# Silu-gate matmuls of the attention branch woven into the per-sequence cache loop, with a narrower TensorE fence

## The chip, the cores and the metric

The kernel runs as one program on the 8 cores of one Trainium2 chip, four cores to a die. Each core has its own TensorE (PE: matmuls, with weight loads as instructions of their own), VectorE (DVE), ScalarE (ACT), GpSimd (POOL) and SyncE (SP), and 16 DMA engines; the engines run their own instruction streams and meet at semaphores. The metric is the device time in microseconds (us) of the slowest core.

## The reference

One layer with three parallel branches over the same normalised input, merged by sigmoid gates. What matters here is the attention branch, once with a prompt memory shared by a sequence, once with a cached memory of 256 tokens for each of 128 sample sequences:

```
h     = rmsnorm(x)
proj  = h @ w_in                      # ..., aq, a_silu, gate_logits
s     = einsum('nlhd,nmhd->nhlm', aq, mk) * 256 ** -0.5
ao    = einsum('nhlm,nmhd->nlhd', softmax(s), mv)
pC    = (ao * silu(a_silu)) @ w_attn_out
...
merged = gt0 * pA + gt1 * pB + gt2 * pC
y      = x + merged @ w_out           # then rmsnorm
```

pA is a convolution branch (depthwise convolution, LayerNorm, silu, times a silu gate), pB a gated linear recurrence. D_MODEL is 2048, the attention width 1024 (4 heads of 256). Each core has 1024 prompt tokens and 16 sample sequences of 8 tokens, so 1152 token columns.

## The kernel before, in words

Activations are kept transposed: hT holds the 2048 channels in 16 chunks of 128 partitions by 1184 columns, of which the last 1152 are the core's tokens. A projection of 128 output channels for a block of 384 columns is a group of 16 matmuls of 128x384 (mm_group, L149), accumulated in one PSUM bank. Three column blocks (tb) cover the 1152 tokens. Weights come by DMA from the POOL queue and are cast from float32 to bf16 on the way: wload_big (L337) fills one of two buffers of 2048x512, wload_sm (L348) one of the four half-size buffers that lie in the same memory. All engines' instructions are written through one replay function (L210), so nearly all rows of the profile carry line 216, and a stage is told by the names of its PSUM tiles.

The recorder (class KB) turns the reads and writes of every operation into semaphore waits (_waits, L89). Order on an engine is the order in which the Python program records the operations. soft_barrier (L193) notes a snapshot of all counts, and every buffer object (Buf) that is made after it carries that snapshot: the first instruction that touches such a buffer waits for all that was recorded before the soft barrier. ps (L262) allocates a PSUM tile and first records pe_fence (L199), a wait of TensorE for every ACT, DVE and POOL operation recorded so far.

The stages in order are: recurrence over the preceding prompt half (p_ppf and others), recurrence branch (p_mpf, p_hpg, ...), convolution branch (p_cpv, p_cpc, then the LayerNorm over blocks and its gate p_csg), attention branch, merge (p_mpg gates, p_mpp projections) and output projection (p_ypy). In the convolution branch the LayerNorm loop (L798 to L805) uses SBUF tiles alone, 24 rounds of two DVE operations and one Silu on ACT; after it the two p_csg tiles are allocated (L806), and 24 groups of 16 matmuls follow (L811 to L821), each with a Silu on ACT and a multiply on DVE.

The attention branch consists of:

- the memory projections (p_apk, p_apkt) and the query projection (p_apq, 24 groups of 16 matmuls, weights by two wload_big);
- the prompt attention (L904 to L926: p_asc, p_aden, p_anum);
- the sample loop (L948 to L961), 16 rounds. Round n issues the loads of the sequence's keys and values on the POOL queue (two buffers each, so those of round n+2 wait for the reads of round n), transposes the keys with 16 PE transposes into p_skt, copies one half on ACT and then the other on DVE, computes the scores p_sscs (16 small matmuls), takes Exp on ACT, and computes p_snum (16 small matmuls) from the values. After the rounds come the sum p_sden, a reciprocal and 8 multiplies into ao (L962 to L967);
- the gate stage (L970 to L987): 24 groups of 16 matmuls into p_asg (8 channel chunks c by 3 column blocks tb), each with a Silu on ACT and a multiply of a piece of ao on DVE.

On PSUM, the sample loop's tiles take 7 of 8 banks: p_skt two, p_sscs two, p_snum two, p_sden one.

Of the kernel before, what the change touches and what calls it, by code (L numbers as in the profile page):

```python
# [6 lines left out]
F32 = mybir.dt.float32  # L7
BF16 = mybir.dt.bfloat16
AF = mybir.ActivationFunctionType
ALU = mybir.AluOpType  # L10
AX = mybir.AxisListType

P = 128
# [54 lines left out]
class KB:  # L68

    def __init__(self, nc):  # L70
        _EPOCH[0] = 0
        _SNAP.clear()
        self.nc = nc
        self.nsem = 0
        self.E = {}
        for n in ("pe", "act", "dve", "pool", "sp"):
            self.E[n] = EngRec(n, self.new_sem("e_" + n), n)
        self.dsems = []

    def new_sem(self, name):  # L80
        self.nsem += 1
# [44 lines left out]
    def op(self, e, fn, reads, writes, signal=True, **kw):  # L126
        E = self.E[e]
        ws = self._waits(e, reads, writes)
        if signal:
            E.count += 1  # L130
            tok = Tok(E.sem, E.count, e)
            E.ops.append((ws, fn, kw, (E.sem, 1)))
            self._commit(tok, reads, writes)
            return tok
        E.ops.append((ws, fn, kw, None))
        return None
# [62 lines left out]
    def pe_fence(self):  # L199
        E = self.E["pe"]  # L200
        ws = []
        for e2 in ("act", "dve", "pool"):
            E2 = self.E[e2]
            if E2.count > 0 and E.waited.get(e2, 0) < E2.count:
                E.waited[e2] = E2.count
                ws.append((E2.sem, E2.count))
        if ws:
            E.ops.append((ws, None, None, None))

# [11 lines left out]
def build_program(phases=("all",)):  # L221
# [45 lines left out]
    with ES:  # L267
# [562 lines left out]
        if ALL or "attn" in phases or alvl < 9:  # L830
            RA = Region(149 * KIB, 200 * KIB)
            RS2 = Region(14 * KIB, 26 * KIB)
            with contextlib.ExitStack() as st:
                memT = RS2.alloc((P, KC, 256), BF16)
                memTB = Buf()
                mark0 = RA.p
                with contextlib.ExitStack() as s1:
                  if alvl >= 1:
# [90 lines left out]
                with contextlib.ExitStack() as s2:  # L929
                  if alvl >= 5:  # L930
                    Kn = [RA.alloc((P, 2, 1024), BF16) for i in range(2)]
                    Vn = [RA.alloc((P, 2, 1024), BF16) for i in range(2)]
                    KTn = [RA.alloc((P, 8, 256), BF16) for i in range(2)]
                    KnB, VnB, KTnB = [Buf(), Buf()], [Buf(), Buf()], [Buf(), Buf()]
                    KnS, VnS = [kb.dsem(), kb.dsem()], [kb.dsem(), kb.dsem()]
                    ETs = RA.alloc((P, 2, NSEQ, 4, LS), BF16)
                    ETsB = Buf()
                    rds = RA.alloc((P, NSEQ, 4, LS), F32)
                    rdsB = Buf()
                    pkt2 = [ps(s2, "skt%d" % i, (P, 8, 256), BF16) for i in range(1)]  # L940
                    pkt2B = [Buf()]
                    scs = [ps(s2, "sscs%d" % i, (P, 512), F32) for i in range(2)]
                    scsB = [Buf(), Buf()]
                    nums = ps(s2, "snum", (P, 8, P), F32)
                    numsB = Buf()
                    dens = ps(s2, "sden", (P, 512), F32)
                    densB = Buf()
                    for n_ in range(NSEQ):  # L948
                        s = n_ % 2
                        kb.dma("pool", KnS[s], Kn[s], kc_d[n_].rearrange("(mt p) f -> p mt f", p=P), [], [KnB[s]])  # L950
                        kb.dma("pool", VnS[s], Vn[s], vc_d[n_].rearrange("(mt p) f -> p mt f", p=P), [], [VnB[s]])
                        kb.transposes([(pkt2[0][:, ch, mt * P:(mt + 1) * P], Kn[s][:, mt, ch * P:(ch + 1) * P], ident_bf) for ch in range(8) for mt in range(2)], [KnB[s], identB], [pkt2B[0]])
                        kb.op("act", "activation", [pkt2B[0]], [KTnB[s]], out=KTn[s][:, 0:4, :], in_=pkt2[0][:, 0:4, :], func=AF.Copy)
                        kb.op("dve", "tensor_copy", [pkt2B[0]], [KTnB[s]], out=KTn[s][:, 4:8, :], in_=pkt2[0][:, 4:8, :])
                        for h in range(4):
                            for mt in range(2):
                                kb.mm_group(scs[s][:, (mt * 4 + h) * LS:(mt * 4 + h + 1) * LS], [(KTn[s][:, 2 * h + dc, mt * P:(mt + 1) * P], qTa[:, 2 * h + dc, TP + n_ * LS:TP + (n_ + 1) * LS]) for dc in range(2)], [KTnB[s], qTaB], [scsB[s]])
                        kb.op("act", "activation", [scsB[s]], [ETsB], out=ETs[:, :, n_, :, :].rearrange("p m h t -> p m (h t)"), in_=scs[s][:, 0:64].rearrange("p (m x) -> p m x", m=2), func=AF.Exp, scale=SC)
                        for h in range(4):
                            for dc in range(2):  # L960
                                kb.mm_group(nums[:, 2 * h + dc, n_ * LS:(n_ + 1) * LS], [(Vn[s][:, mt, (2 * h + dc) * P:(2 * h + dc + 1) * P], ETs[:, mt, n_, h, :]) for mt in range(2)], [VnB[s], ETsB], [numsB])  # L961
                    kb.mm_group(dens[:], [(ones_bf, ETs[:, mt].rearrange("p n h t -> p (n h t)")) for mt in range(2)], [onesB, ETsB], [densB])  # L962
                    kb.op("dve", "reciprocal", [densB], [rdsB], out=rds.rearrange("p n h t -> p (n h t)"), in_=dens[:])
                    for h in range(4):
                        for dc in range(2):
                            kb.op("dve", "tensor_tensor", [numsB, rdsB], [aoB], out=ao[:, 2 * h + dc, TP:T].rearrange("p (n t) -> p n t", t=LS),
                                  in0=nums[:, 2 * h + dc, :].rearrange("p (n t) -> p n t", t=LS), in1=rds[:, :, h, :], op=ALU.mult)  # L967
                kb.soft_barrier()
                RA.p = mark0
                with contextlib.ExitStack() as s2:  # L970
                  if alvl >= 6:
# [5 lines left out]
                    for cb in range(2):  # L977
                        wg, wgB = wload_big(w_in_d[:, 8192 + cb * 512:8192 + (cb + 1) * 512], KC, 512)
                        for ci in range(4):
                            c = cb * 4 + ci  # L980
                            for tb in range(3):
                                s = cnt % 2
                                cnt += 1
                                c0 = tb * 384
                                kb.mm_group(pg[s][:, 0:384], [(wg[:, k, ci * P:(ci + 1) * P], hT[:, k, TAIL + c0:TAIL + c0 + 384]) for k in range(KC)], [hTB] + wgB, [pgB[s]])
                                kb.op("act", "activation", [pgB[s]], [slB[s]], out=sl[s], in_=pg[s][:, 0:384], func=AF.Silu)
                                kb.op("dve", "tensor_tensor", [aoB, slB[s]], [aoB], out=ao[:, c, c0:c0 + 384], in0=ao[:, c, c0:c0 + 384], in1=sl[s], op=ALU.mult)  # L987
# [207 lines left out]
```

How the kernel before makes its waits and increments, by code:

```python
    def replay(self, eng, e):  # L210
        for ws, fn, kw, inc in self.E[e].ops:
            for s, v in ws:
                eng.wait_ge(s, v)
            if fn is None:
                continue
            ins = getattr(eng, fn)(**kw)
            if inc is not None:
                ins.then_inc(inc[0], inc[1])
```

## Time and profile before

| what | value |
|---|---|
| the two timed runs | 2698.33 and 2870.34 us, median 2784.34 us |
| the profiled execution | 2694.21 us |
| its span on the slowest core (core 3) | 2692.6 us (all cores: 2661.3 to 2692.6 us) |
| PE matmul, busy | 1850.1 us (69%) |
| DVE, busy | 732.0 us (27%) |
| ACT, busy | 681.5 us (25%), with 113 table loads, 145.0 us |
| POOL, busy | 140.7 us (5%) |
| mean granted TensorE clock, core 3 | 0.826 |
| chain that ended last | PE 54%, DMA 19%, DVE 12%, ACT 9%, issue 5% |

The span runs from the first to the last instruction of one core. The granted clock is a share of 2.4 GHz: 1.00 is 2.4 GHz and 0.50 is 1.2 GHz. An engine's busy share is a mean over stages with different limits, so the views by stretch of time, below, say more about the stage that the diff touches.

### The profile page before, as it was taken

What the parts mean: (1) busy time and instruction counts of PE and PEld (TensorE: products, weight loads), DVE (VectorE), ACT (ScalarE), POOL (GpSimd) and SP (SyncE); (2) the same over time, 40 slices, a digit from 0 to 9 for tenths busy, and PEclk for the clock granted to TensorE, in tenths of its full rate; (3) what the DMA queues carried; (4) which work ended last, traced back from release to release, by engine and by line L of the source; (5) the groups of instructions that cost most, each with busy time, mean ns of one, the idle gap of its engine ahead of it and who ended that gap; (6) DMA issues with size and microseconds to landing.
All of it is one profiled execution on the core that took longest, in us unless ns stands there. A gap on an engine that the chain in (4) does not pass through costs nothing.

```text
span 2692.6 us, 30753 instructions; the slowest of 8 cores (2661.3 to 2692.6 us)
## 1 busy us (share of the span) xinstructions
PE 1850.1 (69%) x11092; PEld 1041.5 (39%) x11092; DVE 732.0 (27%) x1311; ACT 681.5 (25%) x1254; POOL 140.7 (5%) x170
## 2 busy tenths in 40 slices
PE   2737358661095720796676577944899999999985
PEld 1313234331043410453332343424556666666432
DVE  3332543332133332011223410141122222222114
ACT  3444534552045530211011310212111111111003
POOL 0000000001000000000000000012000000000000
PEclk9968669775598755798888788965999999999998
DMA  8030354105513033842000059059555444555753
GB/s 202 1 49 14 77 127 55 16 1 110 99 17 53 9 73 91 126 65 49 0 0 1 1 102 148 1 92 167 79 71 70 64 62 65 71 71 71 172 110 140
DMA packets 221424, 187.91 MB, mean 70 GB/s; under 512 B 20924, under 2 KB 206396, under 8 KB 216380
## 3 DMA queue, kind: packets, MB, share of 16 engines
q0 software_dynamic: 178528, 121.64, 32.9%
q1 hardware_dynamic: 42748, 64.30, 7.4%
q8 instruction: 91, 1.49, 0.2%
q14 instruction: 57, 0.47, 0.1%
HBM read 286.46 MB, written 22.54 MB: 115 GB/s over the span
## 4 chain that ended last, share of the span: by engine, by line
PE 54%; DMA 19%; DVE 12%; ACT 9%; issue 5%; SPq 0%; DVEq 0%; POOL 0%; ACTq 0%; POOLq 0%
PE p_mpg L216 14%; DVE arena L216 12%; PE p_mpp L216 7%; DMA arena<-w_in 7%; ACT arena L216 6%; PE p_cpc L216 5%; DMA arena<-shgrn 4%; PE p_ypy L216 4%; PE p_hpg L216 3%; ACT L216 3%; DMA arena<-kc 3%; PE p_cpg L216 2%; PE p_apq L216 2%; PE p_csg L216 2%; PE p_asg L216 2%
## 5 line engine op out<-in xcount | busy, mean ns | idle before, releaser
L216 PE MATMUL p_mpg<-arena 128*128 128x384 bf16 x2304 | 398.0, 326 | 1.4 <-DVE arena L216 1.4
L216 ACT ACTIVATE arena<-arena 128x128 bf16<-128x128 f32 (+11 forms) x619 | 270.2, 470 | 433.3 <-DVE arena L216 246.3
L216 PEld LDWEIGHTS p_mpg<-arena 128*128 128x128 bf16 x2304 | 225.4, 98 | 150.6 <-issue 1.8
L216 PE MATMUL p_mpp<-arena 128*128 128x384 bf16 x1152 | 210.8, 326 | 0.0
L216 DVE TENSOR_TENSOR arena<-arena 128x384 bf16<-128x384 bf16 (+8 forms) x274 | 165.7, 611 | 157.6 <-ACT arena L216 120.5
L216 ACT ACTIVATE arena<-p_mpg,arena 128x384 f32<-128x384 f32 x144 | 83.7, 581 | 473.2 <-PE p_mpg L216 473.2
L216 ACT ACT_TABLE_LOAD x113 | 145.0, 1283 | 213.0 <-PE p_ppf L216 52.0
L216 DVE TENSOR_TENSOR arena<-p_mpp,arena 128x384 f32<-128x384 f32 x144 | 80.3, 557 | 419.2 <-PE p_mpp L216 413.4
L216 PE MATMUL p_cpc<-arena 128*128 128x512 bf16 (+1 forms) x744 | 142.1, 352 | 51.0 <-DVE arena L216 51.0
L216 PEld LDWEIGHTS p_mpp<-arena 128*128 128x128 bf16 x1152 | 112.7, 98 | 74.5
L216 PE MATMUL p_ypy<-arena 128*128 128x512 bf16 x576 | 127.8, 384 | 15.2 <-DMA arena<-w_out 10.5
L216 POOL DMA_DIRECT2D arena<-w_in x54 | 61.9, 1149 | 1344.3 <-PE p_mpg L216 465.9
L216 PE MATMUL p_mpf<-arena 128*128 128x384 bf16 x384 | 82.4, 379 | 54.5 <-DMA arena<-w_in 51.5
L216 PE MATMUL p_pu<-arena 64*128 64x128 bf16 (+1 forms) x256 | 26.0, 270 | 135.3 <-DVE arena L216 135.3
L216 DVE TENSOR_SCALAR arena<-arena 128x384 f32<-128x384 f32 (+4 forms) x61 | 43.1, 707 | 272.2 <-ACT arena L216 272.2
L216 DVE SCALAR_TENSOR_TENSOR arena<-arena,p_pu 128x128 f32<-128x128 f32 x256 | 78.7, 343 | 134.2 <-DMA arena<-shgrn 120.8
L216 PEld LDWEIGHTS p_cpc<-arena 128*128 128x128 bf16 x744 | 68.0, 101 | 120.5 <-issue 71.6
L216 PE MATMUL p_hpg<-arena 128*128 128x384 bf16 x384 | 89.7, 409 | 1.7 <-ACT arena L216 1.7
L216 PE MATMUL p_csg<-arena 128*128 128x384 bf16 x384 | 64.7, 333 | 37.1 <-ACT arena L216 37.1
L216 PEld LDWEIGHTS p_ypy<-arena 128*128 128x128 bf16 x576 | 56.4, 99 | 86.4 <-issue 21.4
L216 PE MATMUL p_ppf<-arena 128*128 128x512 bf16 x256 | 61.9, 398 | 39.3 <-DMA arena<-w_in 35.5
L216 PEld LDWEIGHTS p_mpf<-arena 128*128 128x128 bf16 x384 | 41.9, 111 | 89.8 <-issue 71.6
(123 smaller groups left out, 1915.2 us busy)
## 6 DMA issues: line engine op xcount, KB each, us to landing
arena<-w_in POOLq DMA_DIRECT2D x40, 1024.0 KB, 9.2
arena<-w_in POOLq DMA_DIRECT2D x14, 2048.0 KB, 22.7
arena<-x SPq DMA_DIRECT2D x18, 1024.0 KB, 12.0
y<-arena SPq DMA_DIRECT2D x9, 1024.0 KB, 4.9
arena<-xprev SPq DMA_DIRECT2D x8, 1024.0 KB, 9.3
arena<-shgrn SPq DMA_DIRECT2D x32, 256.0 KB, 3.0
hgrn_s<-arena SPq DMA_DIRECT2D x32, 256.0 KB, 2.4
arena<-w_mem_kv POOLq DMA_DIRECT2D x4, 2048.0 KB, 20.8
```

The lines of the kernel that those rows point to most:

```text
L216: ins = getattr(eng, fn)(**kw)
```

## The change

Sixteen of the 24 gate groups of the attention branch (column blocks 0 and 1 of each of the 8 chunks) are recorded in the sample loop, one at the start of each round ahead of the round's key and value loads. Each is 16 matmuls of 128x384 into a new PSUM tile (one buffer, the eighth bank), a Silu on ACT into one of two small SBUF tiles, and a multiply of ao on DVE. The weights of each half of the chunks are loaded by wload_big at rounds 0 and 8. The gate stage after the loop keeps the 8 groups of column block 2, and loads both weight blocks (again).

Separately, op notes for each engine the count of its last operation that has a PSUM operand, and pe_fence waits for that count in place of the count of all operations.

```diff
--- before.py
+++ after.py
@@ -76,6 +76,7 @@
         for n in ("pe", "act", "dve", "pool", "sp"):
             self.E[n] = EngRec(n, self.new_sem("e_" + n), n)
         self.dsems = []
+        self.last_psum = {}
 
     def new_sem(self, name):
         self.nsem += 1
@@ -128,6 +129,10 @@
         ws = self._waits(e, reads, writes)
         if signal:
             E.count += 1
+            for v in kw.values():
+                if hasattr(v, "space") and str(v.space) == "PSUM":
+                    self.last_psum[e] = E.count
+                    break
             tok = Tok(E.sem, E.count, e)
             E.ops.append((ws, fn, kw, (E.sem, 1)))
             self._commit(tok, reads, writes)
@@ -201,9 +206,10 @@
         ws = []
         for e2 in ("act", "dve", "pool"):
             E2 = self.E[e2]
-            if E2.count > 0 and E.waited.get(e2, 0) < E2.count:
-                E.waited[e2] = E2.count
-                ws.append((E2.sem, E2.count))
+            c2 = self.last_psum.get(e2, 0)
+            if c2 > 0 and E.waited.get(e2, 0) < c2:
+                E.waited[e2] = c2
+                ws.append((E2.sem, c2))
         if ws:
             E.ops.append((ws, None, None, None))
 
@@ -833,6 +839,7 @@
             with contextlib.ExitStack() as st:
                 memT = RS2.alloc((P, KC, 256), BF16)
                 memTB = Buf()
+                RS2b = Region(RS2.p, 26 * KIB)
                 mark0 = RA.p
                 with contextlib.ExitStack() as s1:
                   if alvl >= 1:
@@ -945,8 +952,30 @@
                     numsB = Buf()
                     dens = ps(s2, "sden", (P, 512), F32)
                     densB = Buf()
+                    pgf = ps(s2, "asgf", (P, 512), F32)
+                    pgfB = Buf()
+                    slf = [RS2b.alloc((P, 384), BF16) for i in range(2)]
+                    slfB = [Buf(), Buf()]
+                    asil_w = {}
+
+                    def mk_asil(c, tb, idx):
+                        def f_():
+                            cb_ = c // 4
+                            if cb_ not in asil_w:
+                                asil_w[cb_] = wload_big(w_in_d[:, 8192 + cb_ * 512:8192 + (cb_ + 1) * 512], KC, 512)
+                            wg_, wgB_ = asil_w[cb_]
+                            ci = c % 4
+                            c0 = tb * 384
+                            sf = idx % 2
+                            kb.mm_group(pgf[:, 0:384], [(wg_[:, k, ci * P:(ci + 1) * P], hT[:, k, TAIL + c0:TAIL + c0 + 384]) for k in range(KC)], [hTB] + wgB_, [pgfB])
+                            kb.op("act", "activation", [pgfB], [slfB[sf]], out=slf[sf], in_=pgf[:, 0:384], func=AF.Silu)
+                            kb.op("dve", "tensor_tensor", [aoB, slfB[sf]], [aoB], out=ao[:, c, c0:c0 + 384], in0=ao[:, c, c0:c0 + 384], in1=slf[sf], op=ALU.mult)
+                        return f_
+                    asil_jobs = [mk_asil(c, tb, c * 2 + tb) for c in range(8) for tb in range(2)]
                     for n_ in range(NSEQ):
                         s = n_ % 2
+                        if asil_jobs:
+                            asil_jobs.pop(0)()
                         kb.dma("pool", KnS[s], Kn[s], kc_d[n_].rearrange("(mt p) f -> p mt f", p=P), [], [KnB[s]])
                         kb.dma("pool", VnS[s], Vn[s], vc_d[n_].rearrange("(mt p) f -> p mt f", p=P), [], [VnB[s]])
                         kb.transposes([(pkt2[0][:, ch, mt * P:(mt + 1) * P], Kn[s][:, mt, ch * P:(ch + 1) * P], ident_bf) for ch in range(8) for mt in range(2)], [KnB[s], identB], [pkt2B[0]])
@@ -959,6 +988,8 @@
                         for h in range(4):
                             for dc in range(2):
                                 kb.mm_group(nums[:, 2 * h + dc, n_ * LS:(n_ + 1) * LS], [(Vn[s][:, mt, (2 * h + dc) * P:(2 * h + dc + 1) * P], ETs[:, mt, n_, h, :]) for mt in range(2)], [VnB[s], ETsB], [numsB])
+                    while asil_jobs:
+                        asil_jobs.pop(0)()
                     kb.mm_group(dens[:], [(ones_bf, ETs[:, mt].rearrange("p n h t -> p (n h t)")) for mt in range(2)], [onesB, ETsB], [densB])
                     kb.op("dve", "reciprocal", [densB], [rdsB], out=rds.rearrange("p n h t -> p (n h t)"), in_=dens[:])
                     for h in range(4):
@@ -978,7 +1009,7 @@
                         wg, wgB = wload_big(w_in_d[:, 8192 + cb * 512:8192 + (cb + 1) * 512], KC, 512)
                         for ci in range(4):
                             c = cb * 4 + ci
-                            for tb in range(3):
+                            for tb in range(2, 3):
                                 s = cnt % 2
                                 cnt += 1
                                 c0 = tb * 384
```

## Rows read from the trace of the kernel before

**Rows 1.** Stretches: window, length, each engine's busy us and count, clock, DMA share, GB/s.

```profile
892.00:904.00 12.00, 9.44 (x56) 5.02 (x55) 4.05 (x13) 7.07 (x15) 0.00 (x0) 0.78 0.01 2
...
1820.00:1840.00 20.00, 9.54 (x160) 8.48 (x160) 2.59 (x4) 3.75 (x6) 4.21 (x6) 0.50 1.08 169
1894.00:1960.00 66.00, 64.38 (x385) 38.17 (x386) 8.59 (x24) 13.07 (x25) 2.20 (x3) 0.97 0.35 53
```

**Rows 2.** Timeline, entry of the sample loop: start, length, engine, operation, idle before.

```profile
1776.01 1.49 DVE L216 TENSOR_TENSOR arena<-p_anum,arena 128x512 bf16<-128x512 f32 x2
1778.42 0.70 POOL L216 DMA_DIRECT2D arena<-kc  x1 [116.21 <-DVE arena L216]
...
1784.19 1.86 PE L216 MATMUL p_skt<-arena 128*128 128x128 bf16 x16 [10.53 <-DMA arena<-kc]
```

**Rows 3.** Timeline, one round of the sample loop (n = 1).

```profile
1790.89 1.87 PE L216 MATMUL p_skt<-arena 128*128 128x128 bf16 x16 [1.07 <-DMA arena<-kc]
1792.86 1.02 ACT L216 ACTIVATE arena<-p_skt 128x1024 bf16<-128x1024 bf16 x1 [3.74 <-PE p_skt L216]
1793.31 0.70 POOL L216 DMA_DIRECT2D arena<-kc  x1 [2.23 <-PE p_skt L216]
1793.98 0.69 DVE L216 COPY arena<-p_skt 128x1024 bf16<-128x1024 bf16 x1 [5.91 <-ACT arena L216]
...
1794.82 0.57 PE L216 MATMUL p_sscs<-arena 128*128 128x8 bf16 x16 [2.06 <-DVE arena L216]
1795.54 0.22 ACT L216 ACTIVATE arena<-p_sscs 128x64 bf16<-128x64 f32 x1 [1.66 <-PE p_sscs L216]
...
1795.91 0.57 PE L216 MATMUL p_snum<-arena 128*128 128x8 bf16 x16 [0.52 <-ACT arena L216]
```

**Rows 4.** Timeline, end of the sample loop and start of the gate stage.

```profile
1885.31 0.57 PE L216 MATMUL p_snum<-arena 128*128 128x8 bf16 x16 [0.80 <-ACT arena L216]
...
1890.39 3.06 DVE L216 TENSOR_TENSOR arena<-p_snum,arena 128x128 bf16<-128x128 f32 x8
...
1894.21 11.00 PE L216 MATMUL p_asg<-arena 128*128 128x384 bf16 x56 [7.46 <-DMA arena<-w_in]
...
1899.12 1.28 ACT L216 ACT_TABLE_LOAD   x1 [13.96 <-PE p_asg L216]
1900.42 0.49 ACT L216 ACTIVATE arena<-p_asg 128x384 bf16<-128x384 f32 x1
```

**Rows 5.** DMA issues from 1730 to 1960: median us to landing last.

```profile
arena<-kc POOLq DMA_DIRECT2D x16, 512.0 KB, 10.2
...
arena<-w_in POOLq DMA_DIRECT2D x2, 2048.0 KB, 24.8
arena<-w_in POOLq DMA_DIRECT2D x2, 1024.0 KB, 9.2
```

**Rows 6.** Chain of waits: start, length, what; gate bursts of three stages.

```profile
901.66 6.66 PE p_hpg L216 x32
913.08 7.76 PE p_hpg L216 x32
...
1894.21 64.31 PE p_asg L216 x384
...
1963.98 2.60 PE p_mpg L216 x16
```

**Rows 7.** Timeline, LayerNorm loop and start of the convolution gate stage.

```profile
1473.80 0.22 PE L216 MATMUL p_cpst<-arena 128*128 128x128 bf16 x1 [0.18 <-issue]
...
1510.10 0.71 ACT L216 ACTIVATE arena<-arena 128x384 bf16<-128x384 f32 x1 [0.42 <-DVE arena L216]
1511.16 19.01 PE L216 MATMUL p_csg<-arena 128*128 128x384 bf16 x103 [37.14 <-ACT arena L216]
```

**Rows 8.** Timeline, a table load in the recurrence stage and the activation behind it.

```profile
866.75 1.28 ACT L216 ACT_TABLE_LOAD   x1
868.04 0.49 ACT L216 ACTIVATE arena<-p_mpf 128x384 f32<-128x384 f32 x1
```

## The prediction, as made before the changed kernel ran

> **What bounds the kernel now.** I read the stretches of the attention branch first, then the timeline of one round of its sample loop, then the ends of the loop, then every place where a PSUM tile is allocated. In the stretches [rows 1] the reader is to see two different limits side by side. In the sample loop (1820 to 1840) the DMA engines are full (share 1.08, 169 GB/s), PE is busy 9.54 of 20 us and its granted clock is 0.50, 1.2 GHz. In the gate stage (1894 to 1960) PE is busy 64.38 of 66 us at 0.97, nearly always 2.4 GHz, and the DMA share is 0.35. So the change moves PE work from a stage where PE sets the time into one where DMA does.
>
> The rounds of the loop take 6.38 us (p_snum of round 1 starts at 1795.91, that of round 15 at 1885.31 [rows 3, 4], 14 rounds apart): the first p_skt starts at 1784.19, the last p_snum at 1885.31 and ends 0.57 later [rows 2, 4], so the loop from the first transposes to the end is 101.7 us. Within round 1 [rows 3] the chain is in series: transposes at 1790.89, ACT copy at 1792.86, DVE copy at 1793.98, scores at 1794.82, Exp at 1795.54, p_snum at 1795.91, done at 1796.48. That is 5.6 us, so only some 0.8 us of a 6.4 us round are left in which PE waits for keys (that round: 1.07 us [rows 3]). PE's idle time in the loop is therefore mostly not a wait for DMA: it lies inside the chain, between transposes and scores and between scores and p_snum, and the gate group is put ahead of the chain, not into these holes.
>
> **The change part by part.** (1) *The gate stage shrinks.* 24 groups take 64.31 us, and a group at full clock is 2.60 us [rows 6]. The 8 that stay still pay the slow start, so 16 x 2.60 = 41.6 us go. The 7.46 us in which PE waited for the gate weights [rows 4] end nearly where they did: DVE's last multiply into ao ends at 1893.45 (1890.39 + 3.06) and the soft barrier holds PE until then. Gain 0.5 us.
>
> (2) *The convolution gate's fence.* After the last convolution matmuls (1473.80) PE stands idle for 37.14 us, until ACT has ended the last LayerNorm activation at 1510.81 [rows 7]. The narrow fence lets it run at once, but only as far as there are PSUM tiles: two groups. The Silu that frees the first stands behind the 24 LayerNorm activations on ACT, so group 2 starts at about 1510.8 + 0.1 + 0.49 + 0.1 = 1511.5, where group 0 had started at 1511.16, and with the same slow start. Gain 2 x 2.60 - 0.3 = 4.9 us. At every other allocation the first group writes a Buf made after a soft barrier, whose snapshot covers all engines anyway, or reads what the last operations wrote; I cost them at nothing. If AP objects told no PSUM space, the fences would vanish altogether, and this gain would be the same.
>
> (3) *Sixteen groups enter the loop.* Group 0 needs the snapshot only (DVE done at 1777.5 [rows 2]) and runs while the first keys are on their way until 1784.19: 5.2 us at most in a gap of 6.5, free. The other 15 stand at the head of a round. A group costs 2.60 us at full clock and 5.2 at half. Which holds is read from the recurrence stage, where bursts of 32 such matmuls alternate with work in small pieces, as they would here: they take 6.66 and 7.76 us by turns [rows 6], in a stretch with a clock of 0.78 [rows 1]. All at half clock would be 10.4 us; so they run for 2.9 and 5.1 us at half before the clock rises. A single group under the same start is (5.2 + 2.9)/2 = 4.05 or (5.2 + 5.1)/2 = 5.15 us. I take 4.6, the mean, and keep 2.60 and 5.2 as ends.
>
> (4) *Two ACT table loads a round.* Silu and Exp lie in different tables: after the loop's Exps the first Silu is preceded by a load of 1.28 us, which begins only when the matmuls it waits for are done (1899.12, Silu at 1900.42 [rows 4]). So each Exp comes 1.30 us later after the scores, in the chain. The load ahead of Silu runs beside the transposes: Silu is done 1.3 + 0.5 + 0.1 = 1.9 us after the group, and the ACT copy starts 1.97 us after the transposes start [rows 3]. Nothing is added there, but nothing is gained if the transposes run faster at the higher clock either. Bounds of this term a round: 0 (the load placed ahead of the wait) and 2.6 us (both loads twice as long in effect). The Trainium skill (ScalarE: Activation LUTs, What ACT_TABLE_LOAD costs) puts a switch of sets at 2.66 us, a load and a drain of about 1.38 us. In this trace the activation follows a load after 1.29 us (866.75 to 868.04 [rows 8]), so no drain shows; by the page's figure the sum below would be some 44 us higher (1.38 x 2 x 16, an estimate).
>
> A round becomes 4.6 + 5.6 + 1.3 = 11.5 us, against 6.38. From the first transposes to the end: 15 x 11.5 + 6.9 = 179.4 us, 77.7 more than 101.7. What is late next is PE's own queue: transposes wait behind the gate group though their keys are there, and POOL's load of the keys of round n+2 behind the transposes. That load lands in 10.2 us [rows 5], and two rounds are now 23 us, so the keys never end a wait again.
>
> (5) *DMA and queues.* Four wload_big in place of two, each 2048 KB, 24.8 us to landing [rows 5]. On POOL the first stands ahead of the loop's key loads, and waits only for readers of its buffer in the query projection, long before 1777. The second, issued with round 8's, needs nothing newer than that projection, so it starts when POOL is past the values of round 7, two rounds (23 us) before its group; the bound is 0 to 3 us, I take 0. The third and fourth follow the values of round 15 and have two rounds and the 7.5 us tail. With 6.4 us of key and value traffic in an 11.5 us round there is room. The merge's first weights now find only 4 groups (10.4 us) between the release of their buffers and the merge, for a load of half the size of the gate's, so of at most half the 24.8 us; cost 0 to 3 us, taken as 0. The 16 Silu (0.49 us [rows 4]) and DVE multiplies move with their groups and lie beside PE.
>
> The sum: -41.6 - 0.5 - 4.9 + 77.7 = +30.7 us. On the profiled execution of 2694.2 us (span 2692.6) this is 2725 us, 1.1% slower. The lower of the two runs shown (2698) stands beside that execution; the other, 2870, lifts the median of 2784, and I forecast against the former.
>
> **The rivals.** *The clock stays up.* If gates and transposes hold the granted clock at 1.00, a group is 2.60 us, a round 9.5, the loop 149.4 us: +47.7 - 47.0 = +1, 2695 us. For it: PE would be busy 60% of a round. Against: the small pieces after the transposes (5 us with two matmul bursts of 0.57) are like those that follow the recurrence's bursts, and there each burst starts slow again.
>
> *The table switch costs its full price twice a round (the slower side).* Place: ACT's queue in the loop. If a switch takes two loads' length, 2.6 us, the Exp comes 2.6 us late and the Silu holds back the ACT copy by 1.2 us more. That is 1.3 + 1.2 = 2.5 us a round over the forecast, 16 x 2.5 = 40 us, +71, or 2765 us. It passes 2% once a round grows by over 6.6 us in all, that is 1.5 above my 5.1. Against: [rows 8]. The skill's rule named above is of this kind, and by its figure the time is 2769.
>
> *The loop's DMA still hides the groups.* Rounds stay at 6.4 us and the whole gain of 47 us is kept: 2647 us, 1.7% faster. For it: DMA share 1.08. Against: 5.6 us of chain plus even 2.60 of a group is 8.2, over 6.38. With the loads off the chain and full clock it would be 2694 + 15 x 1.8 + 0 - 47, about 2675 us.
>
> *The fence part does nothing.* Then 4.9 us are missing: 2730, inside the forecast.
>
> **How the numbers follow.** The forecast case (groups of 4.05 to 5.2 us, one load in the chain, small waits for weights) spans -8 to +9 for the clock and 0 to +6 for the loads: 2715 to 2740. Chance 0.66. Clock up or mostly up, 2690 to 2715: 0.15. Table switches dearer, 2745 to 2770: 0.12. DMA or the chain hides more, 2647 to 2690: 0.05. Something else 0.02. The range 2690 to 2762 leaves out the fourth case and the upper part of the third. Two per cent, about what a measurement of this kernel can tell from no change, is 54 us, so slower by more needs 2748: most of the third case and some of what else, 0.14. Faster by more than 2% (under 2640) has no case in the sum: 0.02. Within: 0.84.
>
> **What would show it.** In the changed profile: p_sscs to Exp 2.0 us instead of 0.72, with a table load between; two loads a round, 145 in all; rounds of 11.5 us from p_skt to p_skt; gate bursts of 16 in 4.0 to 5.2 us, clock in the loop 0.5 to 0.7, DMA share down to about 0.6, no wait of p_skt for keys after the first; 8 groups in p_asg in some 23 us; p_csg starting near 1474 with two groups, and a wait for ACT before the third. Groups of 2.60 us would prove the clock wrong; an ACT copy later than 2.0 us after the transposes' start, the table term; transposes that wait for keys, that DMA bounds the loop still.

## The result, and the profile after

The changed kernel is 1.0% slower: the ratio of its time to that of the kernel before is 1.0104, 95% interval 1.0084 to 1.0124 (median 2729.7 us of 11 runs against 2704.85 us of 10). Some executions of either kernel take some per cent longer, with a lower granted clock on the cores of one die or both; they stand in these medians and in the first median of 2784 us, and are left out of every ratio here and below. The profiled execution took 2723.58 us, 29.4 us over the 2694.21 of before; the prediction was 2725.

Where these 29 us come from, by the first and last start of each tile's matmuls in the two traces:

| stretch | before, us | after, us | difference |
|---|---|---|---|
| start to the last p_cpst (unchanged code) | 1473.8 | 1479.5 | +5.7 |
| last p_cpst to last p_csg (fence) | 101.7 | 97.4 | -4.3 |
| last p_csg to first p_skt (same code) | 208.7 | 205.4 | -3.3 |
| first p_skt to last p_snum (sample loop) | 101.5 | 174.4 | +72.9 |
| last p_snum to first p_asg | 8.5 | 7.9 | -0.6 |
| gate stage, to the first p_mpg | 65.7 | 24.9 | -40.8 |
| merge and output projection, to the last p_ypy | 704.3 | 703.5 | -0.8 |

The stretches that the change touches (fence, sample loop, the 0.6 us behind it, gate stage) make 27.2 us together; the other 2.2 us come from code that is the same in both kernels.

The page after has a higher granted clock in the slices of the loop (the 27th to 29th of 40 stand at 7, in a stage that stood at 0.50 [rows 1]), and 145 table loads where there were 113:

```profile
PEclk9969668775598855897888888977799999999998
...
L222 ACT ACT_TABLE_LOAD x145 | 186.0, 1283 | 329.5 <-PE p_asgf L222 91.3
```

By stretch (window, length, each engine's busy us and count, clock, DMA share, GB/s), the loop and the gate stage after:

```profile
1782.30:1956.70 174.40, 101.25 (x1007) 63.65 (x1008) 16.44 (x31) 65.45 (x78) 23.10 (x31) 0.75 0.76 121
1964.60:1989.40 24.80, 23.57 (x128) 13.25 (x128) 2.87 (x8) 5.21 (x9) 2.65 (x3) 0.89 0.46 62
```

Against [rows 1] DMA in the loop falls from a share of 1.08 to 0.76 and the clock rises from 0.50 only to 0.75. Neither DMA nor PE is full: the chain within a round sets the time. The timeline after shows one round (n = 1), the rows that answer to [rows 3], with the gate group and two table loads in it:

```profile
1788.54 0.57 PE L222 MATMUL p_snum<-arena 128*128 128x8 bf16 x16 [1.74 <-ACT arena L222]
1788.97 4.48 PE L222 MATMUL p_asgf<-arena 128*128 128x384 bf16 x16
...
1793.29 1.06 PE L222 MATMUL p_skt<-arena 128*128 128x128 bf16 x16
...
1793.53 1.28 ACT L222 ACT_TABLE_LOAD   x1 [5.13 <-PE p_asgf L222]
1794.83 0.49 ACT L222 ACTIVATE arena<-p_asgf 128x384 bf16<-128x384 f32 x1
...
1795.21 1.02 ACT L222 ACTIVATE arena<-p_skt 128x1024 bf16<-128x1024 bf16 x1
...
1796.33 0.69 DVE L222 COPY arena<-p_skt 128x1024 bf16<-128x1024 bf16 x1 [0.55 <-ACT arena L222]
...
1797.17 0.54 PE L222 MATMUL p_sscs<-arena 128*128 128x8 bf16 x16 [2.83 <-DVE arena L222]
...
1797.85 1.28 ACT L222 ACT_TABLE_LOAD   x1 [1.62 <-PE p_sscs L222]
1799.14 0.23 ACT L222 ACTIVATE arena<-p_sscs 128x64 bf16<-128x64 f32 x1
...
1799.51 0.57 PE L222 MATMUL p_snum<-arena 128*128 128x8 bf16 x16 [1.80 <-ACT arena L222]
...
1799.94 4.12 PE L222 MATMUL p_asgf<-arena 128*128 128x384 bf16 x16
```

The reader is to see four things. The transposes at 1793.29 carry no wait for keys any more. The group (p_asgf) took 4.48 us. The Exp starts at 1799.14, 1.97 us after the scores, where it was 0.72 [rows 3], with the table load between. And the ACT copy starts at 1795.21 although the transposes, which now take 1.06 instead of 1.87 us, were done at 1794.35: ACT was busy with the Silu and its table load until then. The round takes 10.97 us from group to group.

The chain of waits (start, length, what) has the groups of 16 in the loop; three of the fifteen:

```profile
1800.08 3.99 PE p_asgf L222 x16
1810.74 5.15 PE p_asgf L222 x16
...
1822.58 4.68 PE p_asgf L222 x16
```

Keys and values land sooner than before, in 5.8 and 6.3 us against 10.2 [rows 5] and 9.6, and the four weight loads of 2048 KB in 15.1; DMA issues from 1690 to 1990:

```profile
arena<-w_in POOLq DMA_DIRECT2D x4, 2048.0 KB, 15.1
arena<-kc POOLq DMA_DIRECT2D x16, 512.0 KB, 5.8
```

The convolution gate after (answers to [rows 7]): two groups run at once, then PE waits 31.22 us for ACT.

```profile
1480.40 5.36 PE L222 MATMUL p_csg<-arena 128*128 128x384 bf16 x32 [0.72 <-DVE arena L222]
...
1516.37 0.85 ACT L222 ACTIVATE arena<-p_csg 128x384 bf16<-128x384 f32 x2
...
1516.98 5.28 PE L222 MATMUL p_csg<-arena 128*128 128x384 bf16 x16 [31.22 <-ACT arena L222]
```

### The profile page after: what moved, and what is told of

It reads as the page before. It is cut to its first block, busy times and chain, and to the rows that moved or that the text cites. A ratio compares the mean times of both kernels' runs of the same rounds, so it can differ in the third digit from the quotient of the medians.

```text
span 2722.0 us, 30759 instructions; the slowest of 8 cores (2689.7 to 2722.0 us)
## 1 busy us (share of the span) xinstructions
PE 1864.1 (68%) x11092; PEld 1039.3 (38%) x11092; DVE 732.3 (27%) x1311; ACT 720.7 (26%) x1286; POOL 142.9 (5%) x172
## 4 chain that ended last, share of the span: by engine, by line
PE 55%; DMA 15%; DVE 12%; ACT 11%; issue 5%; SPq 1%; DVEq 0%; ACTq 0%; POOL 0%; POOLq 0%
PE p_mpg L222 14%; DVE arena L222 12%; ACT arena L222 7%; PE p_mpp L222 7%; PE p_cpc L222 5%; DMA arena<-w_in 5%; ACT L222 4%; DMA arena<-shgrn 4%; PE p_ypy L222 3%; PE p_hpg L222 3%; PE p_asgf L222 2%; PE p_cpg L222 2%; PE p_apq L222 2%; PE p_mpv L222 2%; PE p_cpv L222 2%
## 5 line engine op out<-in xcount | busy, mean ns | idle before, releaser
L222 PE MATMUL p_ypy<-arena 128*128 128x512 bf16 x576 | 126.9, 382 | 15.2 <-DMA arena<-w_out 10.2
L222 PE MATMUL p_asgf<-arena 128*128 128x384 bf16 x256 | 73.8, 472 | 4.6 <-DVE arena L222 4.6
```

The costliest lines, as they stand in the source:

```text
L222: ins = getattr(eng, fn)(**kw)
```

## The experiments

All ratios are to the kernel before, timed on the same chip. "Loop" is the stretch from the first start of p_skt to the last start of p_snum, as above.

| kernel | ratio | 95% interval | loop, us | clock in it |
|---|---|---|---|---|
| changed kernel | 1.0104 | 1.0084 to 1.0124 | 174.4 | 0.75 |
| e1_fence_only | 0.9971 | 0.9949 to 0.9994 | 100.8 | 0.50 |
| e2_loop_only | 1.0110 | 1.0077 to 1.0143 | 174.6 | 0.75 |
| e3_copy_for_silu | 1.0004 | 0.9977 to 1.0030 | 148.0 | 0.71 |
| e4_pairs | 0.9996 | 0.9973 to 1.0019 | 145.1 | 0.69 |
| e5_silu_late | 0.9972 | 0.9953 to 0.9991 | 147.9 | 0.71 |
| e6_in_hole | 0.9917 | 0.9886 to 0.9948 | 126.9 | 0.82 |
| e7_hole_silu_in | 0.9966 | 0.9948 to 0.9984 | 144.0 | 0.82 |
| e8_weights_early | 0.9826 | 0.9797 to 0.9856 | 102.4 | 0.88 |
| e9_early_silu_in | 0.9903 | 0.9864 to 0.9942 | 111.5 | 0.93 |
| e10_all_in_loop | 0.9758 | 0.9731 to 0.9785 | 102.9 | 0.95 |

### The two parts apart

The fence alone: the kernel before with

```diff
+            for v in kw.values():
+                if hasattr(v, "space") and str(v.space) == "PSUM":
+                    self.last_psum[e] = E.count
...
+            c2 = self.last_psum.get(e2, 0)
```

> The fence part alone. My theory: p_csg starts some 30 us earlier with two groups, then waits for ACT; from the last p_cpst to the last p_csg 97.4 us as in the changed kernel, against 101.7 before, so 4 to 5 us less in all (ratio to the kernel before 0.998), and nothing at any other allocation. Rival: the narrow fence also frees PE elsewhere (the stretch from the end of p_csg to the start of p_asc was 3.8 us shorter in the changed kernel): then 8 to 9 us less, ratio 0.997.

Measured: 0.9971 (0.9949 to 0.9994), from the last p_cpst to the last p_csg 96.6 us. In its timeline:

```profile
1476.14 0.22 PE L222 MATMUL p_cpst<-arena 128*128 128x128 bf16 x1 [0.18 <-issue]
...
1477.07 6.92 PE L222 MATMUL p_csg<-arena 128*128 128x384 bf16 x32 [0.72 <-DVE arena L222]
...
1513.66 6.58 PE L222 MATMUL p_csg<-arena 128*128 128x384 bf16 x27 [29.67 <-ACT arena L222]
```

The interval holds both expectations (0.998 and 0.997), so the ratio does not choose; the traces speak against the rival. A gain of 5.1 us (101.7 to 96.6) lies where it was expected, and every other kernel with the narrow fence has much the same (96.6 to 97.4). The profiled execution is 7.7 us shorter in all, and the stretch from p_csg to p_asc, in which the rival saw a gain, is 4.9 us shorter. But that stretch took 153.1 to 159.5 us in the ten kernels with the narrow fence, and 155.4 (e2) and 158.0 (the kernel before) in the two with the wide one: the two ranges overlap, so no effect of the fence can be told there from scatter. What scatters was not isolated.

The loop alone: the changed kernel with the wide fence.

```diff
-            for v in kw.values():
-                if hasattr(v, "space") and str(v.space) == "PSUM":
-                    self.last_psum[e] = E.count
-                    break
+            self.last_psum[e] = E.count
```

> The loop part alone, the fence as wide as before. My theory: the sample loop goes from 101.5 to about 174 us, the gate stage from 65.7 to 25, +33 us in all, ratio 1.012. Rival: the two parts help each other (for example through the state of the clock), and the loop part alone costs less than 28 or more than 38 us.

Measured: 1.0110 (1.0077 to 1.0143), 101.7 us from p_cpst to p_csg as before, 174.6 us in the loop, 25.0 in the gate stage. The interval of the ratio, some 21 to 39 us, is too wide to exclude the rival (under 28 or over 38 us). The stretches do it: loop and gate stage are as long with the wide fence (174.6 and 25.0 us) as with the narrow one (174.4 and 24.9), so the parts do not help each other.

### The table loads

```diff
-kb.op("act", "activation", [pgfB], [slfB[sf]], ..., func=AF.Silu)
+kb.op("act", "activation", [pgfB], [slfB[sf]], ..., func=AF.Copy)
```

> The changed kernel with Copy in place of Silu for the 16 groups in the loop (the silu of those gates is left out), so that no table load is left in the loop. My theory: each round loses the load in front of Exp (1.3 us) and about 0.5 us in which the Silu with its own load holds back the ACT copy when the transposes ran at the higher clock: 16 x 1.3 + 15 x 0.5 = 28 us less than the changed kernel, ratio to the kernel before about 1.000, rounds of 9.4 us. Rival: a switch costs its full double price on the path: 40 us less. Rival: the loads lie beside other work and the round is gate group plus matmuls: 0 to 5 us less.

Measured: 1.0004 (0.9977 to 1.0030), loop 148.0 us, that is 26.4 less. From its timeline, one round:

```profile
1804.97 1.06 PE L222 MATMUL p_skt<-arena 128*128 128x128 bf16 x16
...
1805.29 0.49 ACT L222 ACTIVATE arena<-p_asgf 128x384 bf16<-128x384 f32 x1 [4.71 <-PE p_asgf L222]
...
1806.18 1.02 ACT L222 ACTIVATE arena<-p_skt 128x1024 bf16<-128x1024 bf16 x1 [0.40 <-PE p_skt L222]
...
1808.14 0.54 PE L222 MATMUL p_sscs<-arena 128*128 128x8 bf16 x16 [2.11 <-DVE arena L222]
...
1808.84 0.22 ACT L222 ACTIVATE arena<-p_sscs 128x64 bf16<-128x64 f32 x1 [1.63 <-PE p_sscs L222]
```

Scores to Exp is 0.70 us again, and the ACT copy starts 1.21 us after the transposes instead of 1.92. Over all rounds the two traces give the terms: Exp comes 1.28 us sooner behind the scores in each of 16 rounds, some 20 us; the ACT copy comes 0.6 us sooner on the mean (1.21 to 1.61 us behind the transposes' start, against 1.92 to 2.03), 9 us; and the groups took 0.2 us more each (mean 4.71 against 4.49, at a clock of 0.71 against 0.75), which takes 3 us back. These terms make about 26 of the 26.4 us. Both rivals fall: a double price would have given 40, a hidden one nothing.

The same with the computation whole: the groups' sums are copied raw by DVE, and Silu runs after the loop.

```diff
-kb.op("act", "activation", [pgfB], [slfB[sf]], out=slf[sf], ..., func=AF.Silu)
-kb.op("dve", "tensor_tensor", [aoB, slfB[sf]], [aoB], out=ao[...], ...)
+kb.op("dve", "tensor_copy", [pgfB], [rawB[idx]], out=raw[:, idx, :], in_=pgf[:, 0:384])
...
+# in the gate stage, two of the 16 behind each of the 8 groups
+kb.op("act", "activation", [rawB[i_]], [rawB[i_]], ..., func=AF.Silu)
+kb.op("dve", "tensor_tensor", [aoB, rawB[i_]], [aoB], ...)
```

> The changed kernel with the gate groups where they are, but their result copied raw by DVE into 12 KB of SBUF, and Silu and the multiply of those 16 done after the loop beside the 8 groups of the gate stage. The computation is whole. My theory: the same gain as taking Silu out of the loop, 28 us less than the changed kernel (ratio to the kernel before 1.000), rounds of 9.4 us. Rival: the saving comes back after the loop, because 24 Silus and 24 multiplies must now fit beside 23 us of matmuls: then 5 us or less is gained.

Measured: 0.9972 (0.9953 to 0.9991), loop 147.9 us, gate stage 25.5 us against 24.9. The saving did not come back.

### The clock and the bursts

```diff
-                        if asil_jobs:
-                            asil_jobs.pop(0)()
+                        if asil_jobs and n_ % 2 == 0:
+                            asil_jobs.pop(0)()
+                            asil_jobs.pop(0)()
```

> The changed kernel with two gate groups at the head of every second round, none in the others (second PSUM tile: the bank of p_sden). Same work. My theory: a burst of 32 matmuls takes 6.6 to 7.8 us for two groups, against 2 x 4.5, and only every second round has table loads and a late Exp; the odd rounds fall to 5.6 to 6.4 us. Two rounds take 7.2 + 6.7 + 6.0 = 20 us against 22.4: 8 x 2.4 = 19 us less than the changed kernel, ratio to the kernel before 1.003. Rival (PE's matmul count alone sets the cost, clock and tables do not matter): same time as the changed kernel, 1.010.

Measured: 0.9996 (0.9973 to 1.0019), loop 145.1 us, 29.3 less than the changed kernel where 19 were expected. The second group of a pair stands in p_sden's PSUM bank, so its rows carry that name. From its timeline, one pair of rounds:

```profile
1806.43 5.28 PE L222 MATMUL p_asgf<-arena 128*128 128x384 bf16 x16
...
1811.50 2.85 PE L222 MATMUL p_sden<-arena 128*128 128x384 bf16 x16
...
1820.13 1.87 PE L222 MATMUL p_skt<-arena 128*128 128x128 bf16 x16
...
1825.62 4.28 PE L222 MATMUL p_asgf<-arena 128*128 128x384 bf16 x16
```

The second group of the pair takes 2.85 us right behind the first, which takes 5.07 to the second's start, and the pair of rounds takes 19.2 us. The same matmuls and the same loads of weights cost 29 us less in another order, though one group now waited 4.5 us for its weights (w_in), so the count of matmuls does not set the cost. The experiment does not part clock from tables: it halves the table loads too, and e3 prices sixteen rounds of them at 26 us, so some half of the 29 may be theirs.

### The place in the round

The late Silus of e5 stay, and the group goes from the head of the round to the place between transposes and scores, where PE waited for the copies. Against e5 nothing but this place is different (the diff, shortened, is against the changed kernel).

```diff
-                        if asil_jobs:
-                            asil_jobs.pop(0)()
                         kb.dma("pool", KnS[s], ...)
                         kb.dma("pool", VnS[s], ...)
                         kb.transposes(...)
+                        ev = asil_jobs.pop(0)()      # 16 matmuls
                         kb.op("act", "activation", [pkt2B[0]], [KTnB[s]], ...)
                         kb.op("dve", "tensor_copy", [pkt2B[0]], [KTnB[s]], ...)
+                        ev()                         # raw copy by DVE
```

> As the one with late Silus, and the gate group recorded between the transposes and the scores of its round, where PE waits 2.1 us for the copies. My theory: rounds of 6.4 us (if the clock then stays up: DMA sets the round again) to 8.1 us (if it falls in each round), so the loop takes 102 to 130 us against 174, 44 to 72 us less than the changed kernel, ratio to the kernel before 0.984 to 0.994. Rival: DMA of keys, values and 2 more weight blocks is the bound as soon as the chain is short, 16.8 MB + 8.4 MB at 170 GB/s: the loop with what follows can't get under 125 us.

Measured: 0.9917 (0.9886 to 0.9948), loop 126.9 us, 21.0 less than e5, and the granted clock in it rose from 0.71 to 0.82. The timeline shows rounds of 5 us, shorter than the key traffic can feed for long, and the list of waits shows what fills the rest:

```profile
1805.00 1.05 PE L222 MATMUL p_skt<-arena 128*128 128x128 bf16 x16
...
1805.89 2.76 PE L222 MATMUL p_asgf<-arena 128*128 128x384 bf16 x16
...
1808.49 0.54 PE L222 MATMUL p_sscs<-arena 128*128 128x8 bf16 x16
...
1810.23 1.05 PE L222 MATMUL p_skt<-arena 128*128 128x128 bf16 x16
```

```profile
PE p_asgf L222 <- DMA arena<-w_in: 27.7, 2, 14.0
PE p_skt L222 <- DMA arena<-kc: 19.0, 8, 10.8
```

I had not foreseen the 27.7 us for w_in: with the group recorded after the round's key and value loads, its weights stand behind them on POOL, in rounds 0 and 8. The stretch of its loop shows what stands behind both waits:

```profile
1777.90:1904.80 126.90, 82.31 (x1024) 58.81 (x1026) 19.99 (x32) 19.98 (x32) 23.05 (x31) 0.82 1.06 165
```

DMA is full again, at a share of 1.06, and 126.9 us at 165 GB/s are 20.9 MB. The loop before moved 16.8 MB (101.5 us at 166 GB/s), the keys and values alone; the difference is two weight blocks of 2048 KB. So the recorded rival, by which the weights' traffic keeps the loop from getting under 125 us, is not excluded by this run: the loop is as long as DMA needs for keys, values and two blocks. The table loads at this place:

```diff
+                        kb.op("act", "activation", [scsB[s]], [ETsB], ..., func=AF.Exp, scale=SC)
+                        ev()                         # Silu and multiply, behind Exp
```

> The gate group between transposes and scores, with Silu kept in the loop, after Exp: the table load ahead of Exp is in the chain, the one ahead of Silu is not. My theory: 1.3 us a round more than with late Silus, 16 to 21 us, but still 20 to 45 us less than the changed kernel, ratio to the kernel before 0.993 to 1.002. Rival (the tables set the whole loss): no better than the changed kernel, 1.010.

Measured: 0.9966 (0.9948 to 0.9984), loop 144.0 us, 17.1 more than with late Silus. Then both versions with the weights ahead:

```diff
+                    for cb_ in range(2):
+                        asil_w[cb_] = wload_big(w_in_d[:, 8192 + cb_ * 512:8192 + (cb_ + 1) * 512], KC, 512)
                     for n_ in range(NSEQ):
```

> The gate group between transposes and scores, late Silus, and both gate weight blocks requested ahead of the loop. In the version before this one the profile showed rounds of 5 us at full clock but p_asgf waiting 13.7 us for w_in in round 0 and again some 10 us in round 8, because the load stood behind the keys and values in the POOL queue. My theory: those waits are the whole rest, and DMA of keys and values then sets the round at 6.4 us as before the change: loop 102 to 107 us against 126.9, ratio to the kernel before 0.982 to 0.985. Rival: 4 MB more of weights simply take DMA time wherever they stand, and the loop stays over 115 us.

Measured: 0.9826 (0.9797 to 0.9856), loop 102.4 us, as long as the loop before with no gate group in it (101.5). The stretch of the loop in this kernel, and its waits:

```profile
1781.00:1883.40 102.40, 83.10 (x1023) 60.09 (x1024) 19.99 (x32) 20.00 (x32) 21.79 (x30) 0.88 1.07 166
```

```profile
PE p_skt L222 <- DMA arena<-kc: 22.0, 10, 11.5
```

DMA has a share of 1.07 and 166 GB/s, nearly as in [rows 1], and PE waits for keys again. The rival, a loop of over 115 us, falls. The 24.5 us against e6 are not the queue's order alone: both blocks are now issued at 1698.42 and 1729.61, ahead of the loop, and the DMA share from 1735 to 1760 is 0.37 where it was 0.00 in the kernel before. The blocks take their DMA time where DMA stood idle, and the loop is left with its own 17 MB (102.4 us at 166 GB/s).

> As above, but Silu kept in the loop behind Exp, with two table loads a round. My theory: the chain of a round is 1.1 to 1.9 (transposes) + 2.6 to 4.4 (group) + 0.5 + 0.15 + 1.3 (table) + 0.7 + 0.5 = 6.9 to 9; seen 6.7 to 8.4 in the version with late weights. So 108 to 125 us for the loop, some 10 to 20 us over the version without table loads, ratio 0.986 to 0.992. Rival: the round is bound by DMA at 6.4 us either way and the tables cost nothing here.

Measured: 0.9903 (0.9864 to 0.9942), loop 111.5 us, 9.1 more than e8, just under my 10 to 20. The rival, tables that cost nothing here, falls. They are cheaper than the 17.1 us of e7: most rounds take 6.74 us, where the keys alone allow 6.4, so a part of each load lies in time in which PE would wait for keys.

### A version better than both

All 24 groups in the loop, a second one between Exp and p_snum in odd rounds (every other group stands in p_sden's bank, and its rows carry that name); no gate stage; 3 Silus recorded ahead of the merge's soft barrier, 21 behind it. The last two lines of the diff are in words.

```diff
-asil_jobs = [mk_asil(c, tb, c * 2 + tb) for c in range(8) for tb in range(2)]
+asil_jobs = [mk_asil(c, tb, c * 3 + tb) for c in range(8) for tb in range(3)]
...
                         kb.op("act", "activation", [scsB[s]], [ETsB], ..., func=AF.Exp, scale=SC)
+                        if n_ % 2 == 1:
+                            asil_jobs.pop(0)()()
...
-# gate stage
+for i_ in range(24): Silu of raw[i_], multiply into ao
```

> All 24 gate groups in the loop (one between transposes and scores in each round, a second between Exp and p_snum in every odd round), results kept raw in 18 KB, 3 Silus before the merge and 21 beside its first groups; no gate stage and no second load of the weights. My theory: an odd round needs 1.1 + 2.7 + 0.5 + 2.7 + 0.5 = 7.6 us at full clock, an even one 5 to 6.4, so the loop takes 110 to 118 us, the gate stage of 25 us is gone, and ACT holds the merge back by 0 to 8 us: 15 us less than the version with early weights, ratio to the kernel before 0.976 to 0.980. Rival: what the gate stage saves comes back as a later merge (Silus and multiplies ahead of its first Sigmoids): no better than the version with early weights.

Measured: 0.9758 (0.9731 to 0.9785), the fastest version, 2.4% under the kernel before. Its loop in the stretch view, an odd round of its timeline, and the start of the merge:

```profile
1779.50:1882.40 102.90, 95.95 (x1150) 68.17 (x1151) 23.95 (x40) 22.08 (x35) 21.75 (x30) 0.95 1.05 167
```

```profile
1837.99 2.76 PE L222 MATMUL p_sden<-arena 128*128 128x384 bf16 x16
...
1840.59 0.55 PE L222 MATMUL p_sscs<-arena 128*128 128x8 bf16 x16
...
1840.99 2.76 PE L222 MATMUL p_asgf<-arena 128*128 128x384 bf16 x16
...
1843.59 0.55 PE L222 MATMUL p_snum<-arena 128*128 128x8 bf16 x16
...
1881.58 10.01 ACT L222 ACTIVATE arena<-arena 128x384 bf16<-128x384 bf16 x24
...
1892.01 4.71 PE L222 MATMUL p_mpg<-arena 128*128 128x384 bf16 x16 [8.37 <-DVE arena L222]
```

The loop takes 102.9 us, where 110 to 118 were expected: I had added an odd round's 7.6 us to an even one's 5 to 6.4. Most odd rounds took 6.9 us, even ones of 5 us follow, and the keys set the mean at 6.4. The 24 Silus take 10.01 us in one piece and are all but done when the first p_mpg starts, 9.6 us after the last p_snum; it waited for DVE, whose multiplies into ao end last. The rival, a gate stage whose time comes back as a later merge, falls. The merge and output projection, to the last p_ypy, take 708.5 us against 704.3; the other kernels spread from 703.5 to 706.7 there, so some 2 to 4 us may be the late Silus coming back.

## Why the prediction was right in the mechanism, and where it failed

The mechanism and the size were right (1.1% slower forecast against the profiled execution, 1.04% measured by the ratio). Point by point:

- *Gate stage*, -41.6 forecast: -40.8. The 0.5 us at its start: 0.6.
- *Fence*, -4.9: -4.3 in the changed kernel, -5.1 in e1, with the two groups and the wait for ACT that were described.
- *A group in the loop*, 4.6 us: the fifteen in the chain of waits have a mean of 4.5, from 3.85 to 5.15. The half-clock times read from the recurrence's bursts [rows 6] carried over.
- *The Exp's table load*, 1.30 us a round: 1.97 - 0.72 = 1.25 us.
- *DMA*: no group waited for weights in the changed kernel and no transposes for keys after the first. The keys' landing of 10.2 us was itself a product of full queues, 5.8 once they were not. Two of the signs named were off: the DMA share fell to 0.76 and not to 0.6, since the loop moved 21.1 MB (174.4 us at 121 GB/s), the keys' and values' 16.8 and two weight blocks; and the granted clock was 0.75, above the 0.5 to 0.7 named.
- *The sum of the loop*, 77.7 more: 72.9. A round is (1956.74 - 1788.97) / 15 = 11.2 us, where 11.5 was forecast.

- *The load ahead of Silu*: nothing added, nothing gained from faster transposes. So it was: the ACT copy starts 1.92 us after the transposes' start (1.97 in [rows 3]) though these end 0.8 us sooner. e3 prices what the Silu's side withholds: of its terms, 9 us come from the earlier ACT copy, 3 of which the slower groups take back, and some 20 from the Exp's loads.
- *The rival of the dearer switch*: not seen. An activation starts 1.29 us after its load's start (1797.85 to 1799.14), and e3 gave 26.4 us, not 40. The Trainium skill's 2.66 us for a switch (ScalarE: Activation LUTs, What ACT_TABLE_LOAD costs) differs from this, and the measurement decides: no drain lies in this chain.
- *The rival of the clock that stays up*: not at this place (0.75). The place matters to it: e5 and e6, which differ in nothing else, stand at 0.71 and 0.82, and e8 and e10 reach 0.88 and 0.95.

The mis-sized term of the sum is the loop, by 4.8 us: the group by 0.1 and the rest of a round by 0.2 (6.7 instead of 6.9: the load 1.25 for 1.30, the copy 1.92 for 1.97, and the group starts 0.13 us before the modelled end of p_snum, 1788.97 against 1789.11), fifteen times. With the small errors of the other terms (0.8 in the gate stage, 0.6 in the fence, the other way) the parts that the change touches come to 27.2 us, not 30.7. That the total still came within 2 us of the forecast is luck in this part: the code ahead of the fence took 5.7 us more and the stretch to the loop 3.3 less in the one execution traced, both outside the change. The last 5 us of such a sum are not to be read as precision.

**The step that failed is the one from the sum to the time.** The sum itself, +30.7 us or 1.1% slower, is what came. But it was laid on the one profiled execution of 2694.2 us, while the time given for the kernel before was a median of 2784.34 us. The forecast of 2725 us stands 59 us (2.1%) below that median, and so does the whole range, up to 2762: read against that time, the prediction names a gain. The runs showed a loss in its place: with ten executions the median before is 2704.85 us, the changed kernel's is 2729.7, and the ratio of 1.0104 (1.0084 to 1.0124) excludes a gain. The text knew that the execution of 2870 us lifts the median, and for the mechanism the lower one was the right base; but 2725 us without its base says the opposite of +30.7 us, and a figure for the change against the median was missing.

Why the move cost time, in one chain: the groups were put ahead of a chain in series that PE could not overlap (11.2 us against 6.4 for the keys), at a granted clock of 0.75 (4.5 us a group instead of 2.60), with a table switch in it. Placed in the hole between transposes and scores (e8), with Silu taken out of the loop and the weights moved to a time ahead of it in which DMA was idle, the same 16 groups cost 0.9 us in the loop, and the gain of the smaller gate stage is kept.

## What to carry to other kernels

A stage in which an engine is half idle has room only where that engine waits: look at which instruction it waits for, and record the new work behind the instruction whose result is on its way, not at the head of the round. Check three things for each moved step: the table state of ACT (here each Silu between two Exps brought two loads, one ahead of itself and one ahead of the next Exp), where its weights stand in the DMA queue and whether DMA has room at that time, and whether the PSUM result can be kept raw and finished later. Say against which time a forecast is made, and give the change against it as a ratio. A narrower fence pays only up to the number of free PSUM tiles (two groups here, then 31.22 us of waiting); beyond it the wait moves to the engine that empties them.

## What the runs showed of the hardware

- The same 16 matmuls of 128x384 took 3.85 to 5.15 us at the head of the round, after some 5 us in which PE had only bursts of 0.57 us, and mostly 2.76 us when they filled PE's waits; the granted clock in the loop rose from 0.75 to 0.88 (e8) and 0.95 (e10) with no change to a group. In the dense loop the saving is double, the hole filled and the group shorter.
- In these traces a table load starts at once behind the last activation when the next one has nothing to wait for, and only after the wait when it has: in e7, 1813.18 directly behind Exp, but 1811.64 after 2.50 us of waiting for p_sscs.

```profile
1811.64 1.28 ACT L222 ACT_TABLE_LOAD   x1 [2.50 <-PE p_sscs L222]
1812.94 0.23 ACT L222 ACTIVATE arena<-p_sscs 128x64 bf16<-128x64 f32 x1
1813.18 1.28 ACT L222 ACT_TABLE_LOAD   x1
```

- The fill of PE to 95.95 of 102.9 us (e10) changed next to nothing in what DMA delivered: 167 GB/s, against 166 in the whole loop before.
